# Expert biases in a mixture-of-experts layer: one 96-row selecting matmul a bank, or 3-row matmuls on separate row groups

## What was changed

The tile of all biases and the selecting columns are gone. For each expert, four small DMAs bring three rows of 512 (the three bfloat16 parts) for the gate and up banks, one to partitions 0, 32, 64 and 96 each; two more do so for the down banks. Bias matmuls take three rows of ones and these three rows as operands, so that the banks of a set lie on separate groups of 32 rows. They run together ahead of the first chunk of a set and open the sums (start=True). At the start of a turn TensorE now waits for both of VectorE's reads of the previous gate and up sums. The second pass is changed likewise.

```diff
+            bias_of = bias_dram.rearrange("q (e c) n -> e q (c n)", c=4)
+            def bias_rows(w, part, e):
+                to, s, banks = (bias_gu, w.gu_in, range(4)) if part == "gu" else (bias_dn, w.dn_in, range(2))
+                for g in banks:
+                    o = (g if part == "gu" else 4 + g) * 512
+                    src = bias_of[e, :, o:o + 512] if isinstance(e, int) else \
+                        bias_of[bass.ds(e, 1), :, o:o + 512].rearrange("e q n -> (e q) n")
+                    sp.dma_start(to[32 * g:32 * g + 3, :], src).then_inc(s, 16)
...
-            sp.dma_start(bias3[:, :], bias_dram.rearrange("q (e c) n -> (q e) (c n)", c=4)).then_inc(bias_ready, 16)
+            bias_rows(first, "gu", 0)
+            bias_rows(first, "dn", 0)
...
                 for c in range(CPE * UNROLL):
-                    first.wait_lo(sp, i * UNROLL + (c // CPE - 1), c % CPE)
+                    e = i * UNROLL + (c // CPE - 1)
+                    if c % CPE == 5:
+                        first.wait_used(sp, e, 0)
+                        bias_rows(first, "gu", e + 1)
+                    if c % CPE == 6:
+                        first.wait_used(sp, e - 1, 10)
+                        bias_rows(first, "dn", e)
+                    first.wait_lo(sp, e, c % CPE)
                     sp.dma_start(raw[c % RAW][:, :], wexp[bass.ds((i * (CPE * UNROLL) + c) * P, P), :])\
                       .then_inc(first.raw_in[c % RAW], 16)
...
+            def biases(w, part, e):
+                if part == "gu":
+                    pe.wait_ge(w.gu_in, e * 64 + 64)
+                    for g in range(4):
+                        pe.matmul(bank[g][:, :], ones_b[32 * g:32 * g + 3, :], bias_gu[32 * g:32 * g + 3, :],
+                                  start=True, stop=False)
+                else:
+                    pe.wait_ge(w.dn_in, e * 32 + 32)
+                    for g in range(2):
+                        pe.matmul(bank[4 + g][:, :], ones_b[32 * g:32 * g + 3, :], bias_dn[32 * g:32 * g + 3, :],
+                                  start=True, stop=False)
...
-                if m == 3:
-                    for b in range(2):
-                        o = (2 * half + b) * 512
-                        pe.matmul(banks[b][:, :], pick[:, bass.ds(expert_no, 1)].to_broadcast([96, P]),
-                                  bias3[:, o:o + 512], start=False, stop=False)
...
-                        pe.matmul(banks[b][:, :], xe_hi[:, k, :], w_hi[s][:, cols[b]], start=k == 0, stop=False)
+                        pe.matmul(banks[b][:, :], xe_hi[:, k, :], w_hi[s][:, cols[b]], start=False, stop=False)
...
-                if q == 3:
-                    for b in range(2):
-                        o = 2 * D + 512 * b
-                        pe.matmul(bank[4 + b][:, :], pick[:, bass.ds(expert_no, 1)].to_broadcast([96, P]),
-                                  bias3[:, o:o + 512], start=False, stop=False)
...
+                        if j == 10:
+                            biases(first, "dn", e)
+                        down(j - 10, j % 4).then_inc(first.used, 1)
...
                         if not start:
-                            pe.wait_ge(first.glu_read, e * 2 - 1)
+                            pe.wait_ge(first.glu_read, e * 2)
+                        biases(first, "gu", e)
                     if j == 2:
                         pe.wait_ge(first.tr_lo, 2 if start else e * 4 + 1)
-                    if j == 6 and not start:
-                        pe.wait_ge(first.glu_read, e * 2)
```

More of the change, by code:

```diff
@@ L159, in build_kernel @@
         mask_in = at("mask_in", [P, 8, P], F32, D0)
-        cst_b_in = at("cst_b_in", [P, 4 * P + E], F32, D0 + 4096)
+        cst_b_in = at("cst_b_in", [P, 4 * P], F32, D0 + 4096)
         xT_in = at("xT_in", [P, KT, T], F32, D1)
@@ L178, in build_kernel @@
         xe_lo = at("xe_lo", [P, KT, P], F32R, C0 + 22528)
-        bias3 = at("bias3", [96, 3 * D], BF16, C0 + 26624)
+        bias_gu = at("bias_gu", [P, 512], BF16, C0 + 26624)
+        bias_dn = at("bias_dn", [P, 512], BF16, C0 + 27648)
         aT_hi = [at(f"aT_hi{h}", [P, 4, P], F32R, D1 + 4096 * h) for h in range(2)]
@@ L195, in build_kernel @@
         row_id = cst[:, 3 * P:3 * P + 16]
-        cst_b = small("cst_b", [P, 4 * P + E], BF16)
+        cst_b = small("cst_b", [P, 4 * P], BF16)
         ident_b = cst_b[:, 0:P]
@@ L201, in build_kernel @@
         ones_b = cst_b[:, 3 * P:4 * P]
-        pick = cst_b[0:96, 4 * P:4 * P + E]
         a_up_sb = small("a_up_sb", [16, P], F32)
@@ L280, in build_kernel @@
         yT_hi_ready, yT_lo_ready = sem("yT_hi_ready"), sem("yT_lo_ready")
-        gate_sig, up_done, up_read, merged_ready, merged_hi_ready, merged_lo_ready, bias_split, bias_out, bias_ready = (sem(n) for n in (
-            "gate_sig", "up_done", "up_read", "merged_ready", "merged_hi_ready", "merged_lo_ready", "bias_split", "bias_out", "bias_ready"))
+        gate_sig, up_done, up_read, merged_ready, merged_hi_ready, merged_lo_ready, bias_split, bias_out = (sem(n) for n in (
+            "gate_sig", "up_done", "up_read", "merged_ready", "merged_hi_ready", "merged_lo_ready", "bias_split", "bias_out"))
         out_tile, var_ready, std_ready, shift_ready, normed, scaled, x1_ready, x1T_done, x1T_read = (sem(n) for n in (
@@ L314, in __init__ @@
                 self.gix, self.six = sem(f"{tag}_gix"), sem(f"{tag}_six")
+                self.gu_in, self.dn_in = sem(f"{tag}_gu_in"), sem(f"{tag}_dn_in")
             def count(self, e, j):
@@ L476, in _ @@
                 sp.dma_start(raw[j][:, :], wexp[(CPE + j) * P:(CPE + j + 1) * P, :]).then_inc(first.raw_in[j], 16)
+                if j == 6:
+                    first.wait_used(sp, 0, 0)
+                    bias_rows(first, "gu", 1)
             with sp.Fori(1, turns) as i:
                 for c in range(CPE * UNROLL):
-                    first.wait_lo(sp, i * UNROLL + (c // CPE - 1), c % CPE)
+                    e = i * UNROLL + (c // CPE - 1)
[6 more added lines that the diff above has]
+                    first.wait_lo(sp, e, c % CPE)
                     sp.dma_start(raw[c % RAW][:, :], wexp[bass.ds((i * (CPE * UNROLL) + c) * P, P), :])\
                       .then_inc(first.raw_in[c % RAW], 16)
+            first.wait_used(sp, E - 2, 10)
+            bias_rows(first, "dn", E - 1)
             for j in (4, 5):
@@ L502, in _ @@
                         sp.wait_ge(more.gathered, (j + 1) * 16)
+                        bias_rows(more, "gu", col // NB)
+                        bias_rows(more, "dn", col // NB)
                         for m in range(CPE):
@@ L754, in transposes4, with gate_up @@
                 last.then_inc(w.tr, 1)
-            def gate_up(e, half, m, expert_no):
+            def biases(w, part, e):
[9 more added lines that the diff above has]
+                                  start=True, stop=False)
+            def gate_up(half, m):
                 banks = (bank[2 * half], bank[2 * half + 1])
                 s = (2 * half + m) % 4
-                if m == 3:
-                    for b in range(2):
-                        o = (2 * half + b) * 512
-                        pe.matmul(banks[b][:, :], pick[:, bass.ds(expert_no, 1)].to_broadcast([96, P]),
-                                  bias3[:, o:o + 512], start=False, stop=False)
                 for k2 in range(2):
@@ L773, in gate_up, with down @@
                 return last
-            def down(q, s, expert_no):
-                if q == 3:
-                    for b in range(2):
-                        o = 2 * D + 512 * b
-                        pe.matmul(bank[4 + b][:, :], pick[:, bass.ds(expert_no, 1)].to_broadcast([96, P]),
-                                  bias3[:, o:o + 512], start=False, stop=False)
+            def down(q, s):
                 for k2 in range(2):
@@ L786, in down @@
                     for b in range(2):
-                        pe.matmul(bank[4 + b][:, :], ah, w_hi[s][:, cols[b]], start=k == 0, stop=False)
+                        pe.matmul(bank[4 + b][:, :], ah, w_hi[s][:, cols[b]], start=False, stop=False)
                         pe.matmul(bank[4 + b][:, :], ah, w_lo[s][:, cols[b]], start=False, stop=False)
@@ L806, in turn @@
                         split_ready(e, j)
-                        down(j - 2, j % 4, e - 1).then_inc(first.used, 1)
+                        down(j - 2, j % 4).then_inc(first.used, 1)
                         continue
@@ L814, in turn @@
                         split_ready(e, j)
-                        down(j - 10, j % 4, e).then_inc(first.used, 1)
+                        if j == 10:
+                            biases(first, "dn", e)
+                        down(j - 10, j % 4).then_inc(first.used, 1)
                         continue
@@ L819, in turn @@
                         if not start:
-                            pe.wait_ge(first.glu_read, e * 2 - 1)
+                            pe.wait_ge(first.glu_read, e * 2)
+                        biases(first, "gu", e)
```

(23 more changed lines are left out.)

## The computation

```python
def expert_block(args):
    xb, e = args                      # 128 rows of tokens, one expert
    h = xb @ w_gu[e] + b_gu[e]        # 1024 -> 2048
    gate = jnp.minimum(h[:, 0::2], SWIGLU_LIMIT)
    upv = jnp.clip(h[:, 1::2], -SWIGLU_LIMIT, SWIGLU_LIMIT)
    act = (upv + 1.0) * (gate * jax.nn.sigmoid(SWIGLU_ALPHA * gate))
    return act @ w_dn[e] + b_dn[e]    # 1024 -> 1024
```

## Baseline

| what | value |
|---|---|
| time, median of 3 | 1695.15 us (1693.85 to 1699.72) |
| profiled execution: its time, and its span | 1697.45 us, 1695.7 us |
| TensorE busy (matmul) | 1615.3 us, 95% |
| TensorE weight loads | 1292.2 us, 76% |
| VectorE busy | 1342.7 us, 79% |
| ScalarE busy | 1040.1 us, 61% |
| GpSimd busy | 352.8 us, 21% |
| weights' DMAs (raw), each | 384 of 1024 KB, 7.4 us to landing |
| chain that ended last | PE 89%, DVE 6%, ACT 2%, DMA 1% |

### Profiler output for the unedited kernel

How to read it: one execution, slowest core, us unless ns; L and a number is a source line. 1 busy time by engine, 2 the same in 40 slices (tenths; PEclk the granted TensorE clock), 3 DMA queues, 4 the chain that set the end, 5 groups by cost and what they waited for, 6 DMA issues and landing times.

```text
span 1695.7 us, 21681 instructions
## 1 busy us (share of the span) xinstructions
PE 1615.3 (95%) x7504; PEld 1292.2 (76%) x7505; DVE 1342.7 (79%) x1143; ACT 1040.1 (61%) x908; POOL 352.8 (21%) x235
## 2 busy tenths in 40 slices
PE   7999999999759999999999999999999999999975
PEld 6787666888647888888888888888888888888852
DVE  4644433545659999999999999999999999999955
ACT  4433334322427777777777777777777777777742
POOL 3001212000412222223222222222232222322123
PEclk9999999999679999999999999999999999999987
DMA  7112011235729999999999999999999999999735
GB/s 289 67 59 75 26 50 50 100 119 211 305 85 357 370 362 362 374 364 367 364 356 370 369 363 372 359 363 370 364 359 369 357 370 373 362 367 364 276 124 241
DMA packets 75936, 474.94 MB, mean 280 GB/s; under 512 B 12680, under 2 KB 13592, under 8 KB 22904
## 3 DMA queue, kind: packets, MB, share of 16 engines
q1 hardware_dynamic: 66552, 457.59, 71.4%
q0 software_dynamic: 9344, 16.81, 2.6%
HBM read 469.55 MB, written 21.56 MB: 290 GB/s over the span
## 4 chain that ended last, share of the span: by engine, by line
PE 89%; DVE 6%; ACT 2%; DMA 1%; issue 1%; POOL 0%; SPq 0%; POOLq 0%; ACTq 0%; DVEq 0%
PE bank L769 14%; PE bank L770 13%; PE bank L772 13%; PE bank L787 7%; PE bank L788 7%; PE bank L790 7%; PE bank L524 5%; PE bank L525 5%; PE bank L526 5%; PE bank L529 4%; PE bank L763 2%; PE bank L642 1%; DVE probs L1318 1%; PE bank L666 1%; PE bank L909 1%; DVE w_lo L1371 1%
## 5 line engine op out<-in xcount | busy, mean ns | idle before, releaser
L1371 DVE TENSOR_TENSOR w_lo<-raw,w_hi 128x2048 fp32r<-128x2048 f32 x382 | 862.6, 2286 | 49.4 <-ACT w_hi L1063 49.4
L1063 ACT ACTIVATE w_hi<-raw 128x2048 fp32r<-128x2048 f32 x384 | 731.6, 1914 | 144.7 <-PE bank L772 96.0
L769 PE MATMUL bank<-w_hi,xe_hi 128*128 128x512 f32 x1024 | 418.5, 409 | 1.9 <-DVE w_lo L1371 1.4
L770 PE MATMUL bank<-w_lo,xe_hi 128*128 128x512 f32 x1024 | 400.1, 391 | 0.0
L772 PE MATMUL bank<-w_hi,xe_lo 128*128 128x512 f32 x1024 | 316.6, 390 | 0.0
L769 PEld LDWEIGHTS bank<-w_hi,xe_hi 128*128 128x128 f32 x1024 | 192.9, 188 | 46.6 <-issue 1.8
L772 PEld LDWEIGHTS bank<-w_hi,xe_lo 128*128 128x128 f32 x1024 | 192.5, 188 | 41.6
L770 PEld LDWEIGHTS bank<-w_lo,xe_hi 128*128 128x128 f32 x1024 | 193.1, 189 | 37.6
L787 PE MATMUL bank<-w_hi,aT_hi 128*128 128x512 f32 x512 | 206.2, 403 | 1.5 <-DVE aT_lo L1461 1.5
L1635 POOL COPY six_now<-scatter_ix 128x1 int32 (+1 forms) x32 | 40.6, 1268 | 792.6 <-ACT y_sb L1099 792.6
L788 PE MATMUL bank<-w_lo,aT_hi 128*128 128x512 f32 x512 | 200.2, 391 | 0.0
(11 more groups left out here) (239 smaller groups left out, 1896.6 us busy)
## 6 DMA issues: line engine op xcount, KB each, us to landing
raw<-in_wexp SPq DMA_DIRECT2D x384, 1024.0 KB, 7.4
raw<-in_wmix SPq DMA_DIRECT2D x29, 1024.0 KB, 4.8
y_rows<-y_scratch SPq DMA_DIRECT2D x4, 2048.0 KB, 15.4
xT_in<-in_xT SPq DMA_DIRECT2D x4, 512.0 KB, 7.5
x_tok<-in_x SPq DMA_DIRECT2D x1, 2048.0 KB, 7.8
x_scratch<-x SPq DMA_DIRECT2D x4, 512.0 KB, 3.5
x_end<-x_scratch SPq DMA_DIRECT2D x1, 2048.0 KB, 9.2
out<-ln_t SPq DMA_DIRECT2D x4, 512.0 KB, 2.7
```

The costliest lines, as they stand in the source:

```text
L769: pe.matmul(banks[b][:, :], xe_hi[:, k, :], w_hi[s][:, cols[b]], start=k == 0, stop=False)
L770: pe.matmul(banks[b][:, :], xe_hi[:, k, :], w_lo[s][:, cols[b]], start=False, stop=False)
L1063: A(w_hi[j % 4][:, :], raw[j][:, :], ACT.Copy).then_inc(first.hi, 1)
L1371: TTO(w_lo[j % 4][:, :], raw[j][:, :], w_hi[j % 4][:, :].bitcast(F32), ALU.subtract)\
```

## Forecast, written ahead of the run

TensorE was taken to bound the expert loop; six bias matmuls falling from 1.35 to 0.65 us give back 0.70 us an expert, 22 us over 32 experts. Likeliest time 1672 us, range 1663 to 1693 us.

## Timing with the edit

Run time stayed within half a per cent, down by 0.39%.

The changed kernel takes 1690.22 us (median, 1687.44 to 1693.65) against 1697.7 us for the kernel before in the same runs: ratio 0.9961, 95% interval 0.9949 to 0.9972. That is 6.6 us less of 1697.7 us (1697.7 x 0.0039; the two medians themselves differ by 7.5 us, the means of the twelve runs of each by 6.8 us), where 23 us were forecast. The spans of the two profiled executions, 1695.7 and 1689.3 us, differ by 6.4 us.

What follows compares the result with a forecast made beforehand.

Steps and rivals of the forecast that it cites:

- TensorE sets the pace of the expert loop: In the expert loop, TensorE sets the time: busy for all 800 us between 700 and 1500 us, VectorE for 762.14 us.
- Six bias matmuls cost 1.35 us an expert before: On TensorE before the change, a pair of bias matmuls costs 0.45 us, so an expert's six cost 1.35 us.
- Matmuls on separate row groups overlap: In the expert loop, the four gate and up bias matmuls take about the time of one, the two down ones too.
- the step that failed: Each set of bias matmuls on TensorE was allowed 0.1 us for staggered weight loads; an expert's six take 0.65 us.
- The moved waits and small DMAs cost nothing: Before an expert's first chunk, VectorE's last read ends 2 us before TensorE begins; small DMAs are asked for many chunks ahead.
- VectorE leaves room: In the expert loop VectorE has 38 us of 800 free, 4.7%, and the change asks for 2%.
- The slower case: Row groups don't overlap; matmul changes or late bias rows stall TensorE some 0.3 us an expert: 1705 us; slower by over 0.3%: 0.07.
- The milder case: The expert loop's bias matmuls merely fail to overlap, time stays at 1695 us; chance of within 0.3%: 0.14.

## Review

### Why the prediction had the direction and missed the size

- **TensorE sets the pace of the expert loop: right.** It was busy for 800 of 800 us before and after, and with all bias matmuls of the experts left out the kernel took 1656.55 us, 0.9752 of the time before, still without a gap on TensorE.
- **Six bias matmuls cost 1.35 us an expert before: right.** The timeline has 0.455 us a pair, and one expert's turn of the loop without bias matmuls is 35.87 - 34.52 = 1.35 us shorter than one before the change.
- **Matmuls on separate row groups overlap: right.** Four last 0.40 us together. With all of them on one row group the kernel took 1718.47 us (ratio 1.0126), 27.7 us more by the spans than on separate groups, and 0.78 us more an expert.
- **A set (the bias matmuls of the four gate and up banks, or of the two down banks, run together) costs one matmul's 0.225 us plus an estimated 0.1 us for staggered weight loads: the step that failed.** It was sized as if the neighbours, matmuls of 128 rows, went on at their cadence, and no row stood behind the 0.1 us. Measured is 0.58 us a set. A stagger that grows with the number of matmuls isn't seen: sets of two and of four cost the same. What costs is going from 128-row to 3-row matmuls and back: about 0.09 us ahead of the set, about 0.21 us behind it (0.33 and 0.34 us where 0.2275 is usual), and about 0.05 us in the rest of the chunk that follows. That is 0.35 us a set on top of one matmul. So the six cost 1.16 us instead of the forecast 0.65 us, and the saving is 0.21 us an expert, 6.7 us in all, instead of 0.70 us and 22 us. The length of a whole turn (one expert's pass through the loop) says nearly the same: without the bias matmuls it is 35.70 - 34.52 = 1.18 us shorter than in the changed kernel, and from before to after it fell by 0.18 us (35.87 to 35.70 us; 0.18 by the unrounded lengths), 5.7 us in all.
- **The moved waits and small DMAs cost nothing: right in the loop.** With places, waits and DMAs of the changed kernel and the 96-row operands of before, a turn took 35.89 us against 35.87 us, and the set stood in no hole, so late bias rows don't make it either. The kernel took 1700.59 us, ratio 1.0015 (1.0002 to 1.0028); of these 2.5 us the steady turns account for 0.4 us in the profiled executions, and where the rest comes from stays open.
- **VectorE leaves room: right.** Without the bias matmuls a turn took 34.52 us, less than the forecast asked for (35.87 - 0.70 = 35.17 us), with VectorE busy for 789.53 of 800 us and no gap on TensorE.
- **The slower case named the right mechanism but wanted it without overlap, and priced it too low.** It had no overlap and 0.3 us an expert for changes between 3-row and 128-row matmuls (or for late bias rows), 1705 us. Without overlap the 3-row matmuls cost 36.48 - 35.89 = 0.59 us an expert more than 96-row ones in the same place, and the kernel took 1718.47 us. The overlap gives back 0.78 us and so pays for it. The milder case, a mere lack of overlap and 1695 us, left this price out.
- **The time lies in the forecast range, near its slow end (1690.22 us in 1663 to 1693 us), by no term of the sum.** Overlap, waits and VectorE all went as the sum had them, and with them it gave 1673 us.

The main cause of the small gain is thus the fixed price of a set of 3-row matmuls between 128-row ones. The sharpest number for it: the same six overlapped matmuls in three sets instead of two took 1709.43 us, ratio 1.0071, 17.6 us more by the spans than in two sets, which is 0.55 us for each of 32 added sets (0.58 us by the length of a turn, 36.28 against 35.70 us). The change wins only because it gathers six matmuls, spread before over three pairs, into two sets.

What stays open is the inside of the 0.35 us. About 0.05 us of it goes with the use of several row groups, for on one group a visit costs about 0.30 us ((36.48 - 34.52 - 6 x 0.2275) / 2). Both weight loads at the edges of a set are recorded as not started ahead of their matmuls, but such a record stands beside the 96-row matmuls too and costs nothing there. Whether the price is exposed weight loading or an emptying of the array wasn't separated. Nor was any row count between 3 and 96 run, so where the price begins isn't known.

### What to carry to other kernels

Row groups make small-contraction matmuls overlap, but in a stream of 128-row matmuls each visit costs its own fixed time, here 0.35 us beside the 0.23 us of one matmul. Two overlapped matmuls (0.58 us with the visit) lose to two serial ones that use 96 of the rows (0.455 us), and four win (0.91 us); an estimate from these numbers puts the break-even near 2.5 matmuls a set (0.58 / 0.2275). So gather the small matmuls into as few and as full sets as the banks allow, and price a set by the distances between its neighbours, not by its own duration.

### What the runs showed of the hardware that was not expected

- Matmuls of 96 rows enter and leave a stream of 128-row matmuls at no price: 0.89 us for four, where four at the stream's own distance of 0.2275 us would take 0.91 us. Matmuls of 3 rows pay about 0.35 us a set on several row groups (0.58 us for four or for two), and about 0.30 us on one (1.18 us for four in a row).
- The price doesn't depend on the number of 3-row matmuls in a set: 0.56 us for two, 0.56 us for four, up to the second half of the following chunk.
- An idle weight load before a matmul (0.26 us ahead of the 96-row ones) is no proof of lost time. The distance between matmul starts is.
- Without the bias matmuls VectorE kept up at 789.53 us busy of 800, and TensorE had no gap.
- A busy share of 800 of 800 us hides holes of 0.1 us between matmul starts, since each recorded duration (0.39 us) is longer than the usual distance (0.2275 us).
